# Gated convolution with its gate products two chunks behind, and the first LayerNorm products of a stage later

**Profiler page.** How to read it: one execution, slowest core, us unless ns; L and a number is a source line. 1 busy time by engine, 2 the same in 40 slices (tenths; PEclk the granted TensorE clock), 3 DMA queues, 4 the chain that set the end, 5 groups by cost and what they waited for, 6 DMA issues and landing times.

```text
span 1567.6 us, 25805 instructions; the slowest of 8 cores (1566.7 to 1567.6 us)
## 1 busy us (share of the span) xinstructions
PE 1474.1 (94%) x9834; PEld 960.7 (61%) x9834; DVE 904.8 (58%) x1603; ACT 791.5 (50%) x1368; POOL 174.2 (11%) x303
## 2 busy tenths in 40 slices
PE   4999977789999999999999999999999999999996
PEld 2443754456666666666666666666666666666666
DVE  3304446567765238666228857866776425877646
ACT  1222467667773047775026515526787215676335
POOL 2000004211110011111000010010111001111000
PEclk9999988889999999999999999999999999999998
DMA  9304325164444434444444443443444545576423
GB/s 136 45 14 81 96 76 142 28 96 81 68 72 69 75 59 74 70 80 73 74 70 68 68 73 63 68 69 60 75 76 74 83 74 78 88 130 114 86 37 73
DMA packets 78982, 118.90 MB, mean 76 GB/s; under 512 B 5520, under 2 KB 43152, under 8 KB 78864
## 3 DMA queue, kind: packets, MB, share of 16 engines
q0 software_dynamic: 58592, 95.60, 39.2%
q1 hardware_dynamic: 20272, 21.67, 5.4%
HBM read 200.21 MB, written 8.39 MB: 133 GB/s over the span
## 4 chain that ended last, share of the span: by engine, by line
PE 83%; DVE 8%; ACT 4%; issue 2%; DMA 2%; POOL 0%; DVEq 0%; ACTq 0%; POOLq 0%
PE ps L425 60%; PE ps L630 15%; PE ps L652 3%; PE ps L540 2%; DMA hb<-xT 2%; DVE hr L1022 2%; DVE zz L1006 2%; PE ps L480 1%; DVE hr L1025 1%; DVE cb L1303 1%; ACT arena L814 1%; DVE arena L1313 1%; PE ps L514 1%; ACT zz L720 1%; DVE cb L1306 1%
## 5 line engine op out<-in xcount | busy, mean ns | idle before, releaser
L425 PE MATMUL ps<-hb,ringA 128*128 128x344 bf16 (+9 forms) x5952 | 935.7, 321 | 31.6 <-DMA hb<-xT 19.8
L425 PEld LDWEIGHTS ps<-hb,ringA 128*128 128x128 bf16 x5952 | 589.7, 99 | 373.5 <-issue 109.8
L630 PE MATMUL ps<-arena,ringB 128*128 128x344 bf16 (+5 forms) x1584 | 230.2, 307 | 0.0
L866 ACT ACTIVATE gb<-ps,PT 128x344 bf16<-128x344 f32 (+5 forms) x264 | 144.3, 547 | 157.4 <-PE ps L425 143.9
L738 ACT ACTIVATE hb<-hr,PT 128x344 bf16<-128x344 f32 (+6 forms) x144 | 96.1, 668 | 223.9 <-DVE hr L1025 223.9
L630 PEld LDWEIGHTS ps<-arena,ringB 128*128 128x128 bf16 x1584 | 153.4, 97 | 76.3
L1359 POOL DMA_DIRECT2D ringA<-wA x130 | 92.9, 715 | 799.9 <-PE ps L425 632.0
L720 ACT ACTIVATE zz<-hr,DT 128x344 bf16<-128x344 f32 (+11 forms) x152 | 79.5, 559 | 127.0 <-DVE hr L1215 50.4
L1254 DVE SCALAR_TENSOR_TENSOR hr<-hr,DT,ps 128x344 f32<-128x344 f32 (+5 forms) x72 | 41.0, 569 | 176.6 <-PE ps L630 176.6
L1241 DVE SCALAR_TENSOR_TENSOR cb<-gb,PT,cb 128x1017 f32<-128x1017 bf16 (+3 forms) x60 | 77.2, 1287 | 106.5 <-ACT cb L869 106.5
L869 ACT ACTIVATE cb<-ps,DT,PT 128x330 f32<-128x330 f32 (+3 forms) x180 | 113.5, 631 | 0.0
(11 more groups left out here) (122 smaller groups left out, 1256.3 us busy)
## 6 DMA issues: line engine op xcount, KB each, us to landing
ringA<-wA POOLq DMA_DIRECT2D x130, 512.0 KB, 5.9
ringB<-wB POOLq DMA_DIRECT2D x27, 704.0 KB, 7.8
hb<-xT POOLq DMA_DIRECT2D x6, 688.0 KB, 35.3
hr<-xT SPq DMA_DIRECT2D x2, 2064.0 KB, 11.9
hr<-xT SPq DMA_DIRECT2D x3, 1376.0 KB, 16.4
outT<-hr SPq DMA_DIRECT2D x2, 1376.0 KB, 8.0
hb<-wB POOLq DMA_DIRECT2D x10, 256.0 KB, 8.3
hr<-hr SPq DMA_DIRECT2D x64, 32.2 KB, 2.6
```

Source lines behind the costliest of these rows:

```text
L425: mm = pe.matmul(ps[b][:, 0:n], lhs(k), rhs(k), start=(k == 0), stop=(k == nk - 1))
L630: mm = pe.matmul(ps[bk][:, 0:b - a], w2[:, k, :], hid[:, k, a - lo:b - lo], start=(k == 0), stop=(k == NFC - 1))
L866: act.activation(out=gb[:, a - lo + 1:b - lo + 1], in_=ps[x][:, 0:n], func=AF.Identity, bias=pcol("ffn_b_up", l * 44 + j), scale=1.0) \
```

**Starting point.**

- median of 3 runs: 1573.4 us (1571.49 to 1622.73)
- the profiled execution's own time: 1569.29 us
- its span (slowest core): 1567.6 us
- granted TensorE clock, mean, that core: 0.983
- TensorE busy: 1474.1 us, 94%
- VectorE busy: 904.8 us, 58%
- ScalarE busy: 791.5 us, 50%
- GpSimd busy: 174.2 us, 11%
- VectorE L1025, LayerNorm add, mean of one: 490 ns
- ScalarE L738, LayerNorm output, mean of one: 668 ns
- ScalarE L720, square, mean of one: 559 ns
- ScalarE L869, first reader's end of a feed-forward gate bank, mean of one: 631 ns

**Task.**

```python
def mixer_c(x, w_in, b_in, conv_w, conv_b, w_out, b_out):
    h = x @ w_in + b_in                                   # (B, L, 3*D_C)
    bg, cg, v = jnp.split(h, 3, axis=-1)
    y = bg * dwconv(cg * v, conv_w, conv_b)               # width 3
    return y @ w_out + b_out

def conv_glu(x, w_up, b_up, conv_w, conv_b, w_down, b_down):
    h = x @ w_up + b_up                                   # (B, L, 2*D_FF)
    g, v = jnp.split(h, 2, axis=-1)
    g = dwconv(g, conv_w, conv_b)
    return (jax.nn.silu(g) * v) @ w_down + b_down

# in each layer
h = layer_norm(ALPHA * h + mixer(h), ...)
h = layer_norm(ALPHA * h + conv_glu(h), ...)
```

**Patch.** In m1 each engine follows one list of steps: p0 p1 p2 g0 p3 g1 p4 g2 p5 g3 p6 g4 p7 g5 g6 g7 (p: input products of a chunk, g: its gate products), where it was p0 p1 g0 g1 p2 p3 g2 g3 and so on. The taps of chunk j+2 follow the gate multiplications of chunk j on VectorE, as the centre tap does on ScalarE; weight groups are loaded in the new order. Beside that, the LayerNorm chains of the feed-forward halves make their first paced step at unit 8, and those of the m1 halves at unit 3, where both did it at unit 1; the strides (4 and 1) stay.

```diff
--- before.py
+++ after.py
@@ -68,6 +68,9 @@
 
 GA_M0IN, GA_M0OUT, GA_F0UP, GA_M1IN, GA_M1OUT, GA_F1UP = 0, 6, 10, 32, 44, 48
 NGA = 70
+M1_STEPS = [("p", 0), ("p", 1)] + [x for j in range(6) for x in (("p", j + 2), ("g", j))] + [("g", 6), ("g", 7)]
+M1_GROUP = {("p", j): g for j, g in enumerate((0, 1, 2, 4, 5, 7, 8, 10))}
+M1_GROUP.update({("g", j): (3, 6, 9, 11)[j // 2] for j in range(8)})
 
 def _vec_cols(v):
     v = np.asarray(v, np.float32).reshape(-1, 128)
@@ -312,8 +315,7 @@
     a_order += list(range(GA_M0OUT, GA_M0OUT + 4))
     a_order += [g for h in range(2) for g in range(GA_F0UP, GA_F0UP + 22)]
     for h in range(2):
-        for i in range(4):
-            a_order += [GA_M1IN + 2 * i, GA_M1IN + 2 * i + 1, GA_M1IN + 8 + i]
+        a_order += [GA_M1IN + g for g in (0, 1, 2, 8, 3, 4, 9, 5, 6, 10, 7, 11)]
         a_order += range(GA_M1OUT, GA_M1OUT + 4)
     a_order += [g for h in range(2) for g in range(GA_F1UP, GA_F1UP + 22)]
     A0 = {"in": 0, "out0": 6, ("f0", 0): 10, ("f0", 1): 32, ("m1", 0): 54, ("m1", 1): 70, ("f1", 0): 86, ("f1", 1): 108}
@@ -683,13 +685,12 @@
 
             for x in range(3):
                 pe.wait_ge(*at("hb", ("main", 1, 3 * h + x), 7))
-            for ii in range(4):
-                g = A0["m1", h] + 3 * ii
-                products(2 * ii, g)
-                products(2 * ii + 1, g + 1)
-                w = group(g + 2)
-                gates(2 * ii, 0, g + 2, w)
-                gates(2 * ii + 1, 1, g + 2, w)
+            for kind, j in M1_STEPS:
+                g = A0["m1", h] + M1_GROUP[kind, j]
+                if kind == "p":
+                    products(j, g)
+                else:
+                    gates(j, j % 2, g, group(g))
             out_proj(2, h, ybuf, A0["m1", h] + 12)
 
         m0_in()
@@ -698,17 +699,17 @@
         m0_out0()
         m0_out1()
         bg.drain()
-        bg.begin(ln_chain(main_chain(0, 1)), stride=4)
+        bg.begin(ln_chain(main_chain(0, 1)), base=8, stride=4)
         ffn(0, 0)
-        bg.begin(ln_chain(main_chain(1, 0)), stride=4)
+        bg.begin(ln_chain(main_chain(1, 0)), base=8, stride=4)
         ffn(0, 1)
-        bg.begin(ln_chain(main_chain(1, 1)))
+        bg.begin(ln_chain(main_chain(1, 1)), base=3)
         m1(0)
-        bg.begin(ln_chain(main_chain(2, 0)))
+        bg.begin(ln_chain(main_chain(2, 0)), base=3)
         m1(1)
-        bg.begin(ln_chain(main_chain(2, 1)), stride=4)
+        bg.begin(ln_chain(main_chain(2, 1)), base=8, stride=4)
         ffn(1, 0)
-        bg.begin(ln_chain(main_chain(3, 0)), stride=4)
+        bg.begin(ln_chain(main_chain(3, 0)), base=8, stride=4)
         ffn(1, 1)
 
 
@@ -928,15 +929,16 @@
                                bias=pcol("conv_c_b", j), scale=pcol("conv_c_w", 8 + j)) \
                     .wait_op(*at("cv", h, j, 2), "sem-ge").then_inc(*done("cv_mid", h, j))
 
-            for ii in range(4):
-                products(2 * ii)
-                centre(2 * ii)
-                products(2 * ii + 1)
-                for x in range(3):
-                    bg.unit()
-                centre(2 * ii + 1)
-                for x in range(3):
-                    bg.unit()
+            for kind, j in M1_STEPS:
+                if kind == "p":
+                    products(j)
+                    if j < 2:
+                        centre(j)
+                else:
+                    for x in range(3):
+                        bg.unit()
+                    if j + 2 < 8:
+                        centre(j + 2)
 
         def out_proj():
             for gi in range(4):
@@ -1315,34 +1317,36 @@
                         .wait_op(*at("bg_in", h, j, x), "sem-ge").then_inc(*done("y", h, j, x))
                     bg.unit()
 
-            for ii in range(4):
-                products(2 * ii)
-                taps(2 * ii)
-                products(2 * ii + 1)
-                gates(2 * ii)
-                taps(2 * ii + 1)
-                gates(2 * ii + 1)
+            for kind, j in M1_STEPS:
+                if kind == "p":
+                    products(j)
+                    if j < 2:
+                        taps(j)
+                else:
+                    gates(j)
+                    if j + 2 < 8:
+                        taps(j + 2)
 
         setup()
         m0_conv(m0_in())
         m0_out()
-        bg.begin(ln_chain(main_chain(0, 1)), stride=4)
+        bg.begin(ln_chain(main_chain(0, 1)), base=8, stride=4)
         ffn(0, 0)
         down(0, 0)
-        bg.begin(ln_chain(main_chain(1, 0)), stride=4)
+        bg.begin(ln_chain(main_chain(1, 0)), base=8, stride=4)
         ffn(0, 1)
         down(0, 1)
-        bg.begin(ln_chain(main_chain(1, 1)))
+        bg.begin(ln_chain(main_chain(1, 1)), base=3)
         units = itertools.count()
         m1(0)
         out_proj(2, 0)
-        bg.begin(ln_chain(main_chain(2, 0)))
+        bg.begin(ln_chain(main_chain(2, 0)), base=3)
         m1(1)
         out_proj(2, 1)
-        bg.begin(ln_chain(main_chain(2, 1)), stride=4)
+        bg.begin(ln_chain(main_chain(2, 1)), base=8, stride=4)
         ffn(1, 0)
         down(1, 0)
-        bg.begin(ln_chain(main_chain(3, 0)), stride=4)
+        bg.begin(ln_chain(main_chain(3, 0)), base=8, stride=4)
         ffn(1, 1)
         last_down()
```

**Forecast.** TensorE was taken to bound the kernel (94% of the span), so only its idle time could move. Minus 6 us in the gated stages and near -1 us for LayerNorm made -7 of 1573.4: 1566.4 us, range 1560 to 1573.

**After the run.** New time over old: 0.9944, so faster.

The kernel takes 1563.0 us (median, 1561.57 to 1564.21), against 1573.4 us before; the ratio is 0.9944, 95% interval 0.9926 to 0.9962. It is faster by about half a per cent, inside 2%. Ratios compare only executions in which no die was slowed by a lower granted clock, so they can differ a little from the ratio of two medians. The profiled execution took 1561.57 us, with a span of 1559.8 us on its slowest core, 7.8 us less than the 1567.6 us before.

A forecast was written before the change was run, and what follows sets the result against it.

The forecast's parts named there:

- the order removes the wait for the late taps: Gated convolution stages: taps done before gate products arrive; TensorE's 8.0 and 1.0 us waits shrink to about 3: minus 6 us.
- A smaller claim in that step: Gated convolution stages: the projection behind a chunk's gate products no longer waits; no separate size given.
- the two parts of the change can be priced apart and added: Whole kernel: minus 6 us for gated waits and near -1 us for later LayerNorm products, together -7 us.
- nearly full: Gated stages: VectorE, working in order, was already close to full; no separate size given.
- The prediction's way to a slower kernel: VectorE stalls gated stages as before; delayed squares cost 4 to 5 us with clock in both halves: about 1580 us.
- the feed-forward chains would overrun their halves: Feed-forward ends: step 39 moves from unit 153 to 160 of 156; first-bank wait 3.3 us for 2.10, in two halves.
- a longer wait may cost clock: Two halves with the longer first-bank wait: perhaps a slow clock of 2 us each; about 2 us in the sum.
- Sizes of the other terms: First feed-forward half: wait falls about 1.3 us; the last two chains give 1.1 and about 4 us.
- The LayerNorm part together: Later chain starts, feed-forward halves and gated starts: -3.3 us plus about 2 us for the clock, near -1 us.

**Why the forecast of the total held, and which step missed.**

The kernel went from 1573.4 to 1563.0 us (medians), 10.4 us less, of which the two profiled executions show 7.8 us. The main cause is time that TensorE no longer waits, in two places. The two gated halves (the halves of the changed mixer, m1) are 3.9 us shorter, since with the new order the taps of a chunk are done when its gate products arrive, so that these products are taken out of their banks without delay; the later chain starts take back a large part of that gain. The third feed-forward half is 4.7 us shorter, since its first LayerNorm products come later and no longer wait 2.4 us for casts, with a slow clock of 1.7 us behind the wait. Against that the fourth feed-forward half is 3.8 us longer, most of it slow clock behind a new wait. Summed over all stages from the first feed-forward half to the down products of the last, the profile has 6.6 us less; the rest of its 7.8 us lies in parts that have the same instructions before and after.

The forecast was 7 us less. That the stages came so near to it is in part luck, as two misses cancel. The gated halves were forecast 6.3 us shorter (6 us of waits, +0.8 and -1.1 us at their starts) and are 3.9 us shorter. The feed-forward halves were forecast 1.0 us shorter together, clock included, and are 2.7 us shorter, of which up to 3 us either way depend on where the slow clock fell in these two executions.

**That the order removes the wait for the late taps: right, and larger than forecast.** The prediction kept 3 us of 9 us of waiting and took 6 us off. With the new order alone, the waits on VectorE's filter work and LayerNorm steps in these halves fell from 9.0 to 1.0 us and the two halves from 251.16 to 241.15 us; that kernel took 1560.2 us, ratio 0.9903 (0.9866 to 0.9941). A smaller claim in that step missed: the projection behind the gated products was to wait no longer, but with both parts of the change it still waited 0.70 and 0.57 us for the last gate multiplication, where it had waited 0.57 and 0.58 us.

**That the two parts of the change can be priced apart and added: wrong, and this is the step that missed.** The prediction priced the later chain start of the gated halves only by the waits at their starts. In the changed kernel TensorE still waits 7.4 us inside the gated halves, not 3 us. With the later starts alone the halves take 248.54 us, with both parts 247.29 us: beside the later starts the order is worth 1.3 us, without them 10.0 us. With only the chains of the gated halves put back to unit 1 in the changed kernel, the 7.4 us fell to 1.0 us, and the halves to 243.65 us, though 1.39 and 1.09 us of waiting came back at their starts. Counted as idle time of TensorE in the two halves, the order gains nothing beside the later starts: 8.8 us with the later starts alone, 9.5 us with both parts. Its 1.3 us are busy time for the same products, 239.7 to 237.8 us, probably from stalls too short to be listed.

The traces show how. VectorE was not "nearly full" in these halves, as the prediction had it: it was busy for 181.4 of 251.2 us before and for 180.8 of 247.3 us after. What counts is a stretch in which its work piles up. Six product banks let TensorE run about 7 us ahead of VectorE (an estimate, six groups of 8 products at 0.145 us). VectorE needs more than that where a chunk's gate multiplications (L1315), the centre tap that it sits through (L928, on ScalarE) and two taps of 1.28 us each stand in a row with LayerNorm steps between them. Here 7.8 us pass from the first gate multiplication to the end of the input multiplication (L1298) that frees the bank:

```profile
837.46 0.56 DVE L1315 SCALAR_TENSOR_TENSOR arena<-ps,PT,cb 128x329 bf16<-128x329 f32 x1
...
840.92 1.22 ACT L928 ACTIVATE cb<-arena,PT 128x1015 f32<-128x1015 bf16 x1
...
842.17 1.28 DVE L1305 SCALAR_TENSOR_TENSOR cb<-arena,PT,cb 128x1015 f32<-128x1015 bf16 x1 [0.48 <-ACT cb L928]
...
843.49 1.28 DVE L1308 SCALAR_TENSOR_TENSOR cb<-arena,PT,cb 128x1015 f32<-128x1015 bf16 x1
844.68 0.56 DVE L1298 SCALAR_TENSOR_TENSOR arena<-ps,PT,tf 128x330 bf16<-128x330 f32 x1
```

A pair of LayerNorm sums occupies TensorE for 2.35 us in banks of its own. With the early start it comes just ahead of the point where the bank is needed and gives VectorE that time; with the start two units later it comes just behind it, and TensorE stands still first and does the sums afterwards:

```profile
845.38 1.29 PE L427 MATMUL ps<-hb,ringA 128*128 128x329 bf16 x8 [1.85 <-DVE arena L1298]
846.51 2.50 PE L427 MATMUL ps<-zz,ones 128*128 128x344 bf16 x16
```

The place of the sums is read from the traces; no run moved them by themselves. That it is VectorE's backlog, two runs show: with a third buffer, so that the centre tap is ready before the gate multiplications end, the changed kernel's 7.4 us became 2.7 us; with one of the two taps left out they became nothing, and the halves took 238.91 us.

The prediction's way to a slower kernel was that VectorE stalls TensorE in the gated halves as long as before and that late squares cost 4 to 5 us with the clock in both the second and the fourth feed-forward half. The stall came true for the most part (7.4 of 9.0 us). The late squares made the second feed-forward half 0.6 us and the fourth 3.8 us longer, and the 2.4 and 4.7 us gained in the first and third outweigh that.

**That the feed-forward chains would overrun their halves: right in place and size.** A chain is the background LayerNorm of the half before, dealt out in steps. A half has 156 units, and with the start at unit 8 and not 1 the chain's step 39 moved from unit 153 to 160. Forecast were a wait of 3.3 us for the first bank at the start of halves 2 and 4, where 3.02 and 3.00 us stand, and 1.9 us at the start of the first gated half, where 2.10 us stand. With those chains begun at unit 4, so that they end with unit 156, all three waits vanished and the kernel took 1552.7 us, 10.4 us less than the changed kernel by the medians. A start at unit 4, not 8, keeps the gain at the stage starts and pays nothing for it.

The wait comes about on ScalarE. It was idle for 11.59 us, up to 565.73 us, in front of one LayerNorm output whose input came late, with eight squares behind it whose inputs, the residual adds of the first tile, were done at 558.81 us. The Trainium skill, PSUM — Partial Sum Buffer, section Engine vs sequencer instructions, says that the queues of ScalarE, VectorE and GpSimd are strictly first in, first out. The trace agrees for ScalarE.

**That a longer wait may cost clock: right, with a size that varies.** Forecast were 2 us in each of halves 2 and 4, of which the sum took 2 us. On the changed kernel's slowest core the granted clock was 0.50, the lower level of 1.2 GHz, from 1297.5 to 1302 us behind the 3.00 us wait of half 4, and 40 products took 8.91 us; behind the 3.02 us wait of half 2 the clock stayed at 1.00 and the same 40 took 6.02 us. The other cores, in the same execution, had the same waits. Behind that of half 4 four of them took 6.03 us for the 40 products and three 7.70 to 7.71 us; behind that of half 2 the eight cores took 6.02 us (five) or 7.70 us (three). So a wait of this length costs between nothing and 3 us, and one core's trace does not tell which. Core 1 of that execution, beside the 8.91 us of core 6:

```profile
1296.65 6.03 PE L427 MATMUL ps<-hb,ringA 128*128 128x347 bf16 x40 [3.00 <-ACT cb L870]
```

At the full clock, 16 products of 344 columns filled the 2.33 us from 399.49 to 401.82 us, 145.6 ns each. The Trainium skill, TensorE: Matmul & The Clock Gate, part 1, section "Wait — 56ns, not 53.3ns?", gives a matmul's start-to-start as its columns at 2.4 GHz and about 2.5 ns; worked out from this, an estimate, 344 columns take 145.8 ns. The trace agrees.

**Sizes of the other terms.** The third feed-forward half gained 4.65 us (forecast 4.1): 2.44 us of waiting for casts, some 1.7 us of slow clock, and a shorter wait ahead of the down products (0.91 for 1.28 us). The 1.7 us hold for the profiled core: before the change six of the eight cores had this slow clock there and two had not. The first gained 2.4 us, not 1.3. The LayerNorm part together was forecast at -3.3 us and +2 us of clock; with the gated starts it measured -2.8 us, clock included. By the medians the gain was 3.4 us more than the forecast. In the profiles 1.7 us of the difference come from the time ahead of the first feed-forward half, where the instructions are the same in both.

**What to carry to other kernels.**

Two changes that shift the same engine's work against a ring of buffers can't be priced one by one: find the point where the slow engine's backlog peaks, and ask on which side of it each block of independent work falls once both are in. When background work is dealt out by counted units, count to its last step as well as to its first; a start delayed past the slack at the end puts the next stage's first work, on every in-order engine, behind the old stage's last result.

**What the runs showed of the hardware.**

A TensorE wait of 2 to 3 us was followed by slower products on some cores and not on others, at the same place of the program and in the same execution. Before the change all eight cores waited 2.29 to 2.44 us at the start of the third feed-forward half; six then took 4.11 to 4.19 us for 16 products and two took 2.52 to 2.53 us. Behind 3.02 us at the start of the second half, 40 products took 6.02 us on five cores of the changed kernel and 7.70 us on three. A difference of up to 3 us at such a place in single traces can therefore not be put down to the program from such traces alone.
